# Expert rows fetched as quarter rows and turned on VectorE instead of on TensorE

## The chip, the cores and the metric

The kernel runs on one core of one Trainium2 chip. The metric is device time in microseconds of one execution. TensorE (PE), VectorE (DVE), ScalarE (ACT), GpSimd (POOL) and SyncE (SP) run their own instruction streams and meet at semaphores; SP and POOL issue the DMAs.

## The reference

One encoder layer on two groups of 1024 tokens with shared weights; all is fp32, D = 1024. The change lies in the last part, a mixture of 16 experts in which each expert chooses its tokens:

```python
aff = softmax(xf @ w_router)                  # per group, 1024 tokens x 16 experts
gate, idx = top_k(aff.T, cap)                 # cap = 2 * 1024 / 16 = 128 tokens for each expert
xe = xf[idx]
hid = silu(einsum('ecd,edf->ecf', xe, w_gate)) * einsum('ecd,edf->ecf', xe, w_up)
ye = einsum('ecf,efd->ecd', hid, w_down) * gate[..., None]
y = zeros_like(xf).at[idx].add(ye)
x = x + gate2 * rmsnorm(y, g_post_ffn)
```

## The kernel before, in words

A first part writes the normed rows to `h2` in HBM. `experts` then goes through the 16 experts, 128 rows in each of two groups (`GROUPS`), so three products of 2 x 128 rows with a 1024 x 1024 matrix for each: GATE, UP and DOWN. Precision is kept by splitting each fp32 operand into a high part (`*_hi`, type fp32r) and the remainder (`*_lo`): each product is three matrix multiplications, hi·hi, hi·lo and lo·hi.

A matrix arrives in four pieces (`NP`) of 256 rows, 1 MB each, through one ring of four places: SP loads a piece into `wf`, ACT writes `w_hi`, DVE subtracts to `w_lo`, PE multiplies. A place's next `w_hi` waits until PE is done with its piece (`piece_done`), its next load until `w_lo` is written. TensorE needs the row index of the weights on the partitions, and the same index of the x rows, so the x rows must be turned.

PE takes the matrices in the order UP(e), GATE(e+1), DOWN(e), UP(e+1), and so on. Between the halves of UP(e) it turns the gathered rows of expert e+1 (`turn_x`: 16 transposes of 128x128 from `xe` into PSUM), and between the halves of GATE(e+1) the hidden rows of expert e (`turn_h`). ACT and DVE take x out of PSUM as `x_hi` and `x_lo` (`turned_out`). GATE(e+1) starts only with `x_ready` set.

POOL fetches the rows by indirect DMA (`gather`: one DMA for each group, 128 rows of 4 KB by the indices in `index_c`) and adds the results to `y` in HBM (`scatter`, an accumulating indirect DMA for each group). Experts 0 to 7 run in a hardware loop, 8 to 15 are written out. From expert 9 on each expert also finishes up to four units of 128 output rows (`window`, two at a time): POOL loads rows of `y` and `x1` (`load_unit`), ACT squares, DVE takes the mean, POOL the root, DVE scales and adds (`result`), POOL stores. This is the final stage. In expert 13 units 16 to 19 are loaded, in 14 units 20 to 23, in 15 units 24 and 25 and the last expert's own rows. A scatter of expert e stands on POOL behind the units of its window.

Of the kernel before, what the change touches and what calls it, by code (L numbers as in the profile page):

```python
# [13 lines left out]
P = 128  # L14
# [2074 lines left out]
def experts(nc, io):  # L2089
# [25 lines left out]
    mats = [io[f"w_expert_{n}"].rearrange("e (q a p) n -> e q p a n", p=P, a=PIECE) for n in ("gate", "up", "down")]  # L2115
    with ExitStack() as ctx:
# [16 lines left out]
        idx_in = s.part([P, 2, GROUPS], U32)  # L2133
# [10 lines left out]
        x_hi = s.sb("x_hi", [P, 2, GROUPS, KC, P], F32R)  # L2144
        x_lo = s.sb("x_lo", [P, 2, GROUPS, KC, P], F32R)
# [20 lines left out]
        gathered = s.soft_sem("gathered")  # L2166
# [46 lines left out]
        def col(e, g):  # L2213
            return slice(g * EW + e, g * EW + e + 1)

        def is_last(e, n=1):
            return isinstance(e, int) and e >= NE - n
# [27 lines left out]
        def _(pool):  # L2245
            nc.gpsimd.memset(zero[:, :], 0.0)
            nc.gpsimd.memset(row0[:, :], float(SEQ + HALF))
            nc.gpsimd.memset(mhalf[:, :], -0.5)
            identity(nc, pool, ident)
# [13 lines left out]
            def gather(e, j, first=False):  # L2263

                if not first:
                    pool.wait_ge(x_turned, ONE + e * BK)
                if not isinstance(e, int):
                    nc.gpsimd.tensor_copy(idx_in[:, j, :], by_expert(index_c, e))
                    pool.drain()
                for g in range(GROUPS):  # L2270
                    at = index_c[:, col(e, g)] if isinstance(e, int) else idx_in[:, j, g:g + 1]
                    pool.indirect_dma_start(xe[:, g, :], None, io["h2"], bass.IndirectOffsetOnAxis(ap=at, axis=0)).then_inc(first_x[g] if first else gathered, 16)
                    if first and g == 0:
                        nc.gpsimd.memset(row0[:, :], 0.0).then_inc(first_begun, 1)
# [18 lines left out]
            gather(0, 0, True)  # L2293
# [38 lines left out]
            def body(e, j):  # L2332
                if not is_last(e, 2):
                    gather(e + 2, j)
                ns = window(e)
                if ns:
                    pool.wait_ge(added, (ZEROS + e * GROUPS) * 16)
                    for half in (ns[0:2], ns[2:4]):
                        for n in half:
                            load_unit(n)  # L2340
                        if is_last(e) and half:
                            pool.wait_ge(x_turned, ONE + (e + 1) * BK)
                            for g in range(GROUPS):
                                load_last(g)
# [15 lines left out]
        def _(act):  # L2360
# [8 lines left out]
            def turned_out(e, dst, turned, done, bs=range(BK)):  # L2369

                for b in bs:
                    act.wait_ge(turned, ONE + e * BK + b + 1)
                    bank = acc[:, dst[1], b, :].rearrange("p (k t) -> p k t", t=P)
                    nc.scalar.activation(dst[0][:, b // 2, b % 2 * 4:b % 2 * 4 + 4, :], bank, ACT.Copy).then_inc(done, 1)

# [39 lines left out]
            turned_out(0, (x_hi[:, 0], 0), x_turned, x_hi_ready)  # L2415
# [5 lines left out]
            def body(e, j):  # L2421
# [9 lines left out]
                else:  # L2431
                    split(e + 1, GATE, range(0, 2))
                    turned_out(e + 1, (x_hi[:, 1 - j], 1 - j), x_turned, x_hi_ready)
# [25 lines left out]
        def _(dve):  # L2459
# [27 lines left out]
            nc.vector.tensor_copy(gate_c[:, :], acc[:, 0, 0, 0:R]).then_inc(cols_ready, 1)  # L2487

# [5 lines left out]
            def turned_out(e, hi, lo, j, hi_ready, done, bs=range(BK)):  # L2494
                for b in bs:
                    dve.wait_ge(hi_ready, ONE + e * BK + b + 1)
                    part = lambda t: t[:, b // 2, b % 2 * 4:b % 2 * 4 + 4, :].rearrange("p k t -> p (k t)")
                    nc.vector.tensor_tensor(part(lo), acc[:, j, b, :], part(hi).bitcast(F32), ALU.subtract).then_inc(done, 1)  # L2498

# [38 lines left out]
            turned_out(0, x_hi[:, 0], x_lo[:, 0], 0, x_hi_ready, x_ready, range(0, 2))  # L2538
            split(0, GATE, range(2, NP))
            turned_out(0, x_hi[:, 0], x_lo[:, 0], 0, x_hi_ready, x_ready, range(2, BK))  # L2540
            split(0, UP)

            def body(e, j):
# [234 lines left out]
```

## Time and profile before

| what | us |
|---|---|
| median of three runs | 2404.55 (2403.05 to 2406.19) |
| profiled execution, first to last instruction | 2402.6 |
| PE busy in it | 2296.1 |

The span leaves out what lies before the first and after the last instruction; the median of the runs is 1.95 us above it, and no other time of the profiled execution is listed.

### The profile page before, as it was taken

To read this page: it belongs to the slowest core of one execution; us is meant where nothing else is said; L and a number is where in the kernel's file an instruction comes from. 1 tells how busy PE (TensorE), PEld (TensorE's weight loads), DVE (VectorE), ACT (ScalarE), POOL (GpSimd) and SP (SyncE) were. 2 spreads that over 40 slices of the span, in tenths; PEclk is the share of its full clock that TensorE was granted. 3 is DMA by queue.
4 is the path that set the end of the run, shared out by engine and by line. 5 is a ranking of instruction groups with operands and counts; after the bars stand their busy time and mean duration, and the time that the engine had idled before them with its cause. 6 is when DMAs were issued, how large, how long until landed. Compare 5 with 4: busy or idle time off the path is not lost. (4 is left out here: it accounts for less than half of the span.)

```text
span 2402.6 us, 35196 instructions
## 1 busy us (share of the span) xinstructions
PE 2296.1 (96%) x13583; PEld 1915.1 (80%) x13583; DVE 1208.7 (50%) x1881; ACT 1103.8 (46%) x1828; POOL 603.2 (25%) x676
## 2 busy tenths in 40 slices
PE   6999999999999999999947999999999999999997
PEld 4679989777899897667736888888888888888886
DVE  3222334554413346665566555544445556666655
ACT  4223444655433436665543444444444455555552
POOL 3004342443133324430021011111110122222434
PEclk9999999999999999999978999999999999999999
DMA  8835445658454459764547566666666678888785
GB/s 319 259 107 182 145 160 185 191 150 185 122 194 141 162 177 249 228 180 158 170 189 263 204 211 221 214 226 210 207 203 231 216 268 309 322 308 291 284 302 175
DMA packets 239040, 511.49 MB, mean 213 GB/s; under 512 B 36981, under 2 KB 128005, under 8 KB 235825
## 3 DMA queue, kind: packets, MB, share of 16 engines
q1 hardware_dynamic: 190960, 394.78, 49.0%
q0 software_dynamic: 47936, 114.77, 16.0%
q8 instruction: 93, 1.52, 0.3%
q14 instruction: 51, 0.41, 0.1%
HBM read 415.32 MB, written 93.69 MB: 212 GB/s over the span
## 5 line engine op out<-in xcount | busy, mean ns | idle before, releaser
L2492 DVE TENSOR_TENSOR moe_w_lo<-moe_wf,moe_w_hi 128x2048 fp32r<-128x2048 f32 x192 | 439.5, 2292 | 456.6 <-ACT moe_w_hi L2367 450.0
L2367 ACT ACTIVATE moe_w_hi<-moe_wf 128x2048 fp32r<-128x2048 f32 x192 | 367.8, 1916 | 551.4 <-PE moe_acc L2630 550.5
L2630 PE MATMUL moe_acc<-moe_w_hi,moe_x_hi 128*128 128x512 f32 x1024 | 401.7, 392 | 0.9 <-DVE moe_x_lo L2498 0.6
L2630 PE MATMUL moe_acc<-moe_w_hi,moe_x_lo 128*128 128x512 f32 x1024 | 398.9, 390 | 0.0
L2630 PE MATMUL moe_acc<-moe_w_lo,moe_x_hi 128*128 128x512 f32 x1024 | 398.4, 389 | 0.0
L2630 PEld LDWEIGHTS moe_acc<-moe_w_hi,moe_x_hi 128*128 128x128 f32 x1024 | 192.3, 188 | 40.7 <-DVE moe_x_lo L2498 0.8
L2630 PEld LDWEIGHTS moe_acc<-moe_w_hi,moe_x_lo 128*128 128x128 f32 x1024 | 192.2, 188 | 40.3
L2630 PEld LDWEIGHTS moe_acc<-moe_w_lo,moe_x_hi 128*128 128x128 f32 x1024 | 192.4, 188 | 38.9
L1793 PE MATMUL banks<-fr_w_hi,fr_h_hi 128*128 128x256 f32 x768 | 223.2, 291 | 0.0
L1793 PE MATMUL banks<-fr_w_lo,fr_h_hi 128*128 128x256 f32 x768 | 217.0, 283 | 0.0
L1793 PE MATMUL banks<-fr_w_hi,fr_h_lo 128*128 128x256 f32 x768 | 216.9, 282 | 0.0
L1784 PE MATMUL banks<-fr_h_hi,fr_w_hi 128*128 128x512 f32 x496 | 204.3, 412 | 1.9 <-DVE fr_h_lo L1381 1.1
L2630 PE MATMUL moe_acc<-moe_w_hi,moe_h_hi 128*128 128x512 f32 x512 | 199.3, 389 | 0.0
L2630 PE MATMUL moe_acc<-moe_w_hi,moe_h_lo 128*128 128x512 f32 x512 | 199.2, 389 | 0.0
L2630 PE MATMUL moe_acc<-moe_w_lo,moe_h_hi 128*128 128x512 f32 x512 | 199.2, 389 | 0.0
L1784 PE MATMUL banks<-fr_h_hi,fr_w_lo 128*128 128x512 f32 x496 | 194.2, 392 | 0.0
L1784 PE MATMUL banks<-fr_h_lo,fr_w_hi 128*128 128x512 f32 x496 | 193.7, 390 | 0.0
L1030 ACT ACTIVATE fr_stage<-banks 128x512 f32<-128x512 f32 (+1 forms) x114 | 67.3, 590 | 271.9 <-PE banks L1784 146.2
L1362 DVE TENSOR_TENSOR fr_w_lo<-fr_w_raw,fr_w_hi 128x1024 fp32r<-128x1024 f32 x56 | 73.6, 1316 | 208.3 <-ACT fr_w_hi L1018 208.3
L906 POOL DMA_DIRECT2D fr_v<-scratch_vov x224 | 156.5, 740 | 81.9 <-PE banks L1963 80.6
L1793 PEld LDWEIGHTS banks<-fr_w_hi,fr_h_hi 128*128 128x128 f32 x768 | 146.8, 191 | 4.9 <-issue 4.8
L1793 PEld LDWEIGHTS banks<-fr_w_lo,fr_h_hi 128*128 128x128 f32 x768 | 147.0, 191 | 0.1
(294 smaller groups left out, 4083.4 us busy)
## 6 DMA issues: line engine op xcount, KB each, us to landing
moe_wf<-in_w_expert_gate SPq DMA_DIRECT2D x64, 1024.0 KB, 4.9
moe_wf<-in_w_expert_up SPq DMA_DIRECT2D x64, 1024.0 KB, 4.9
moe_wf<-in_w_expert_down SPq DMA_DIRECT2D x64, 1024.0 KB, 5.8
fr_w_raw<-in_w_units SPq DMA_DIRECT2D x28, 1024.0 KB, 7.2
fr_bias<-in_na_bias SPq DMA_DIRECT2D x16, 1520.0 KB, 11.1
fr_a_w<-in_w_ada POOLq DMA_DIRECT2D x16, 1024.0 KB, 9.0
scratch_qk_t<-fr_stage SPq DMA_DIRECT2D x64, 256.0 KB, 2.5
scratch_vov<-fr_stage SPq DMA_DIRECT2D x96, 128.0 KB, 2.2
```

The lines of the kernel that those rows point to most:

```text
L906: pool.dma_start(v[j][p0:CHUNK, CH_AT[rb] + n, :], v_view[2, m, r0:r0 + k, cols_, :]).then_inc(nv_loaded[j], 16)
L1030: nc.scalar.activation(out, product, ACT.Copy).then_inc(evac_done, 1)
L1362: nc.vector.tensor_tensor(w_lo[:, h % 2, k, :], w_raw[:, h % 2, k, :], w_hi[:, h % 2, k, :].bitcast(F32), ALU.subtract).then_inc(w_lo_read ...
L1784: mm = nc.tensor.matmul(ps[:, b % 2, :], w[x1][:, slot, k, a * P:(a + 1) * P], h[x2][:, k, t * HALF:(t + 1) * HALF], start=start, stop=stop)
L1793: mm = nc.tensor.matmul(ps[:, b % 2, part * QW:(part + 1) * QW], h[x1][:, k, tile:tile + P], w[x2][:, slot, k, :], start=(k == 0 and i == ...
L2367: nc.scalar.activation(w_hi[:, q, :, :], wf[:, q, :, :], ACT.Copy).then_inc(w_hi_ready, 1)
L2492: nc.vector.tensor_tensor(w_lo[:, q, :, :], wf[:, q, :, :], w_hi[:, q, :, :].bitcast(F32), ALU.subtract).then_inc(w_lo_ready, 1)
L2630: mm = nc.tensor.matmul(acc[:, j, b, :], x[:, g, k, :], w[:, q, a, h * HALF:(h + 1) * HALF], start=(k == 0 and i == 0), stop=(k == KC - 1 ...
```

## The change

The rows of experts 1 to 15 are fetched as quarter rows: `h2` is viewed as rows of 256 values, and four indirect DMAs for each group bring quarter q of row 32t + r to partition 32q + r, place t. Their indices, four times the row number plus q, are made once at the start (`index_rep`, four more transposes on PE, `index_q`). DVE then turns each group with one instruction that transposes 32x32 blocks, reading every eighth value, into `x_raw`, which lies in the memory of `x_lo`. Partition p then holds the values 8p to 8p+7 of the rows, so the gate and up matrices are loaded with rows 8p + 2q and 8p + 2q + 1 on partition p: 8 KB in one run, 32 KB from one partition to the next, where before a piece was two 4 KB rows for each partition out of 1 MB in one run. ACT and DVE make `x_hi` and `x_lo` from SBUF, two instructions of 128x1024 each instead of four of 128x512. PE turns only the rows of expert 0, which come as whole rows, and now reads every eighth value of them. In the final stage the gather of a group stands behind two `load_unit`s and no longer ahead of the window.

The core of the diff (of the functions shown last, `turn_x` and `x_out` are those of DVE, and the last lines are those of `body` on PE):

```diff
+    by_rows = [io[f"w_expert_{n}"].rearrange("e (p q a) n -> e q p a n", p=P, a=PIECE) for n in ("gate", "up")]
+    mats = by_rows + [io["w_expert_down"].rearrange("e (q a p) n -> e q p a n", p=P, a=PIECE)]
+    h2_quarters = io["h2"].rearrange("t (q n) -> (t q) n", q=4)
...
+            def gather(e, j, gs=range(GROUPS)):
+                if isinstance(e, int) and e == 1:
+                    pool.wait_ge(first_turned, ONE + BK)
+                    pool.wait_ge(quarters_ready, 1)
+                else:
+                    pool.wait_ge(x_turned, ONE + (e - 1) * GROUPS)
...
+                for g in gs:
+                    for t in range(4):
+                        at = index_q[:, t, col(e, g)] if isinstance(e, int) else idx_in[:, j, t, g:g + 1]
+                        pool.indirect_dma_start(quarter_rows(g)[:, t, :], None, h2_quarters,
+                                                bass.IndirectOffsetOnAxis(ap=at, axis=0)).then_inc(gathered[g], 16)
...
             def body(e, j):
-                if not is_last(e, 2):
+                ns = window(e)
+                if not ns and not is_last(e, 2):
                     gather(e + 2, j)
-                ns = window(e)
                 if ns:
                     pool.wait_ge(added, (ZEROS + e * GROUPS) * 16)
-                    for half in (ns[0:2], ns[2:4]):
+                    for h, half in enumerate((ns[0:2], ns[2:4])):
                         for n in half:
                             load_unit(n)
+                        if not is_last(e, 2):
+                            gather(e + 2, j, range(h, h + 1))
...
             nc.vector.scalar_tensor_tensor(index_f[:, :], early[:, :], row0[:, :], late_f[:, ::-1], ALU.add, ALU.add).then_inc(top_ready, 1)
+            dve.drain()
+            each_slot = index_f[:, :].rearrange("r (t n) -> r t n", t=4).unsqueeze(2).to_broadcast([R, 4, 4, QT])
+            nc.vector.tensor_copy(index_rep[:, :, :, :], each_slot).then_inc(rep_ready, 1)
             dve.wait_ge(top_turned, ONE + 1)
...
+            def turn_x(e, j):
+                dve.wait_ge(piece_done, ONE + piece(e - 1, GATE, NP))
+                for g in range(GROUPS):
+                    dve.wait_ge(gathered[g], e * 64)
+                    columns = quarter_rows(g).rearrange("p t (c m) -> p t m c", m=KC)
+                    turned = x_raw[:, j, g, :, :].rearrange("p m (t r) -> p t m r", t=4)
+                    nc.vector.transpose(turned, columns).then_inc(x_turned, 1)
+            def x_out(e, j):
+                for g in range(GROUPS):
+                    dve.wait_ge(x_hi_ready, ONE + (e - 1) * GROUPS + g + 1)
+                    nc.vector.tensor_tensor(x_lo[:, j, g, :, :], x_raw[:, j, g, :, :], x_hi[:, j, g, :, :].bitcast(F32),
+                                            ALU.subtract).then_inc(x_ready, 1)
...
+                    turn_x(e + 1, 1 - j)
                     split(e + 1, GATE, range(0, 2))
-                    turned_out(e + 1, x_hi[:, 1 - j], x_lo[:, 1 - j], 1 - j, x_hi_ready, x_ready)
+                    x_out(e + 1, 1 - j)
...
-                    products(e, UP, j, x_hi[:, j], x_lo[:, j], range(1, 2))
-                    turn_x(e + 1, 1 - j)
-                    products(e, UP, j, x_hi[:, j], x_lo[:, j], second)
-                    pe.wait_ge(x_ready, ONE + e * BK + 2 * BK)
+                    products(e, UP, j, x_hi[:, j], x_lo[:, j], range(1, NP))
+                    pe.wait_ge(x_ready, ONE + (e + 1) * GROUPS)
+                    pe.wait_ge(ye_ready, ONE + e * GROUPS)
```

How the instructions move is seen at three places. On PE, in the middle of UP(14), there stood before (`moe_xe` are the gathered rows, `moe_parts` holds the identity):

```order
L2630 MATMUL moe_acc<-moe_w_lo,moe_x_hi 128x512
L2630 MATMUL moe_acc<-moe_w_hi,moe_x_lo 128x512
L2641 MATMUL moe_acc<-moe_parts,moe_xe 128x128 x16
L2630 MATMUL moe_acc<-moe_w_hi,moe_x_hi 128x512
L2630 MATMUL moe_acc<-moe_w_lo,moe_x_hi 128x512
```

and now:

```order
L2693 MATMUL moe_acc<-moe_w_lo,moe_x_hi 128x512
L2693 MATMUL moe_acc<-moe_w_hi,moe_x_lo 128x512
L2693 MATMUL moe_acc<-moe_w_hi,moe_x_hi 128x512
L2693 MATMUL moe_acc<-moe_w_lo,moe_x_hi 128x512
L2693 MATMUL moe_acc<-moe_w_hi,moe_x_lo 128x512
```

The 16 transposes are gone, here and in the 14 other experts. On DVE, from the last units of window 13 (`moe_fy`, `moe_fx`) to GATE(15), there stood before:

```order
L2520 SCALAR_TENSOR_TENSOR moe_fy<-moe_fy,moe_parts,moe_rows 128x1024
L2526 TENSOR_TENSOR moe_fx<-moe_fx,moe_fy 128x1024
L2492 TENSOR_TENSOR moe_w_lo<-moe_wf,moe_w_hi 128x2048 x4
L2498 TENSOR_TENSOR moe_x_lo<-moe_acc,moe_x_hi 128x512 x4
L2492 TENSOR_TENSOR moe_w_lo<-moe_wf,moe_w_hi 128x2048 x2
```

and now:

```order
L2578 SCALAR_TENSOR_TENSOR moe_fy<-moe_fy,moe_parts,moe_rows 128x1024
L2584 TENSOR_TENSOR moe_fx<-moe_fx,moe_fy 128x1024
L2535 TENSOR_TENSOR moe_w_lo<-moe_wf,moe_w_hi 128x2048 x2
L2550 STREAM_TRANSPOSE moe_x_raw<-moe_xe 128x4x8x32 x2
L2535 TENSOR_TENSOR moe_w_lo<-moe_wf,moe_w_hi 128x2048 x2
L2555 TENSOR_TENSOR moe_x_lo<-moe_x_raw,moe_x_hi 128x1024 x2
L2535 TENSOR_TENSOR moe_w_lo<-moe_wf,moe_w_hi 128x2048 x2
```

Two transposes stand between the last two pieces of UP(14) and the first two of GATE(15), and `x_lo` comes from SBUF. On POOL, window 13 read before, with the gather of expert 15 ahead of it:

```order
L2272 DMA moe_xe<-scratch_h,moe_parts 128x1024 x2
L2306 DMA moe_fy<-scratch_y,moe_parts 128x1024
L2307 DMA moe_fx<-scratch_x,moe_parts 128x1024
L2306 DMA moe_fy<-scratch_y,moe_parts 128x1024
L2307 DMA moe_fx<-scratch_x,moe_parts 128x1024
L2317 TENSOR_TENSOR moe_parts<-moe_parts 128x1 x2
L2330 DMA out<-moe_fx,moe_parts 2048x1024 x2
```

and now:

```order
L2334 DMA moe_fy<-scratch_y,moe_parts 128x1024
L2335 DMA moe_fx<-scratch_x,moe_parts 128x1024
L2334 DMA moe_fy<-scratch_y,moe_parts 128x1024
L2335 DMA moe_fx<-scratch_x,moe_parts 128x1024
L2301 DMA moe_xe<-scratch_h,moe_parts 128x256 x4
L2345 TENSOR_TENSOR moe_parts<-moe_parts 128x1 x2
L2358 DMA out<-moe_fx,moe_parts 2048x1024 x2
```

The four DMAs of a group stand between two units' loads and their roots, and the window's second half has another four in the same place.

## Rows read from the trace of the kernel before

**Rows 1.** The page: span, and busy time of each engine.

```profile
span 2402.6 us, 35196 instructions
PE 2296.1 (96%) x13583; PEld 1915.1 (80%) x13583; DVE 1208.7 (50%) x1881; ACT 1103.8 (46%) x1828; POOL 603.2 (25%) x676
```

**Rows 2.** Stretches: busy per engine, granted clock, DMA share, GB/s.

```profile
0.00:20.00 20.00, 4.43 (x21) 0.71 (x25) 2.99 (x6) 7.28 (x18) 6.33 (x15) 1.00 0.91 353
1526.00:1595.00 69.00, 69.00 (x322) 57.53 (x321) 34.69 (x24) 31.15 (x28) 9.86 (x8) 1.00 0.66 214
2008.00:2077.00 69.00, 69.00 (x323) 57.54 (x321) 44.73 (x36) 35.77 (x36) 15.13 (x20) 1.00 0.84 305
```

**Rows 3.** Chain of waits, expert 13: start, us, what.

```profile
2214.79 1.75 PE moe_acc L2641 x16
2216.54 21.81 PE moe_acc L2630 x96
2238.35 1.75 PE moe_acc L2641 x16
...
2283.64 1.75 PE moe_acc L2641 x16
```

**Rows 4.** PE's transposes of gathered rows, all of the run.

```profile
L2641 PE MATMUL moe_acc<-moe_parts,moe_xe x256: 270/273/329, 1282.7 to 2285.1; 128*128 128x128 f32 x128
```

**Rows 5.** Timeline of DVE, UP(13) and GATE(14).

```profile
2205.95 2.29 DVE L2492 TENSOR_TENSOR moe_w_lo<-moe_wf,moe_w_hi 128x2048 fp32r<-128x2048 f32 x1 [0.56 <-ACT moe_w_hi L2367]
2211.39 2.29 DVE L2492 TENSOR_TENSOR moe_w_lo<-moe_wf,moe_w_hi 128x2048 fp32r<-128x2048 f32 x1 [3.14 <-ACT moe_w_hi L2367]
...
2224.07 2.29 DVE L2492 TENSOR_TENSOR moe_w_lo<-moe_wf,moe_w_hi 128x2048 fp32r<-128x2048 f32 x1 [2.54 <-ACT moe_w_hi L2367]
```

**Rows 6.** Instructions on the unit rows: ns min/median/max; landing of their loads.

```profile
L2407 ACT ACTIVATE moe_zero<-moe_fy x26: 1060/1063/1067, 1959.6 to 2371.1; 128x1024 f32<-128x1024 f32 x26
...
L2526 DVE TENSOR_TENSOR moe_fx<-moe_fx,moe_fy x26: 1225/1226/1228, 1971.3 to 2379.3; 128x1024 f32<-128x1024 f32 x26
...
L2591 DVE TENSOR_TENSOR moe_fy<-moe_xe,moe_rows x2: 691/692/692, 2382.7 to 2388.1; 128x512 f32<-128x512 f32 x2
...
DMA to landing us min/median/max: 5.6/8.3/11.4
```

**Rows 7.** Landing of the weight pieces, all of the run.

```profile
DMA to landing us min/median/max: 4.8/5.0/13.8
```

**Rows 8.** DMA of 1389 to 1871 us: POOL's queue, packets, MB, share.

```profile
q0 software_dynamic: 4031, 14.67, 12.3%
```

**Rows 9.** Timeline of DVE and PE at the start of the experts.

```profile
1277.81 0.23 DVE L2486 CAST moe_parts<-moe_acc 128x64 uint32<-128x64 f32 x1 [0.43 <-PE moe_acc L2617]
1279.54 4.49 DVE L2492 TENSOR_TENSOR moe_w_lo<-moe_wf,moe_w_hi 128x2048 fp32r<-128x2048 f32 x2 [1.37 <-POOL moe_parts L2274]
1285.32 0.50 PE L2630 MATMUL moe_acc<-moe_w_hi,moe_x_hi 128*128 128x512 f32 x1 [0.59 <-DVE moe_x_lo L2498]
```

**Rows 10.** Timeline of POOL, windows 13 to 15.

```profile
2216.81 1.02 POOL L2272 DMA_INDIRECT moe_xe<-scratch_h,moe_parts  x1 [5.17 <-PE moe_acc L2641]
...
2224.97 2.20 POOL L2307 DMA_INDIRECT moe_fx<-scratch_x,moe_parts  x1 [0.30 <-issue]
...
2261.88 0.94 POOL L2307 DMA_INDIRECT moe_fx<-scratch_x,moe_parts  x1 [0.30 <-issue]
...
2269.59 1.52 POOL L2317 TENSOR_TENSOR moe_parts<-moe_parts 128x1 f32<-128x1 f32 x1 [2.66 <-DVE moe_parts L2512]
...
2277.84 2.53 POOL L2290 DMA_INDIRECT scratch_y<-moe_ye,moe_parts  x1 [0.30 <-issue]
...
2296.36 0.94 POOL L2306 DMA_INDIRECT moe_fy<-scratch_y,moe_parts  x1 [0.31 <-issue]
...
2389.11 0.57 POOL L2317 TENSOR_TENSOR moe_parts<-moe_parts 128x1 f32<-128x1 f32 x1 [1.04 <-DVE moe_parts L2597]
```

**Rows 11.** Timeline of ACT: the square of unit 21.

```profile
2305.08 1.06 ACT L2407 ACTIVATE moe_zero<-moe_fy 128x1024 f32<-128x1024 f32 x1
```

More of the change, by code:

```diff
@@ L2165, in experts @@
         gcol_ready = s.sem("gcol_ready")
-        gathered = s.soft_sem("gathered")
+        gathered = [s.soft_sem(f"gathered{g}") for g in range(GROUPS)]
+        first_turned, first_hi_ready, first_ready = (s.sem(f"first_{n}") for n in ("turned", "hi_ready", "ready"))
+        rep_ready, rep_turned, quarters_ready = (s.soft_sem(n) for n in ("rep_ready", "rep_turned", "quarters_ready"))
         x_turned = s.sem("x_turned")
@@ L2248, in _ @@
             nc.gpsimd.memset(mhalf[:, :], -0.5)
+            for q in range(4):
+                pool.drain()
+                nc.gpsimd.memset(quarter[q * QT:(q + 1) * QT, :], float(q))
+            pool.drain()
             identity(nc, pool, ident)
@@ L2261, in _, with gather_first @@
             by_expert = lambda t, e: t[:, :].rearrange("p (g e) -> p g e", g=GROUPS)[:, :, bass.ds(e, 1)].squeeze(2)
[L2263 to L2268, printed above, removed]
-                    pool.drain()
[L2270 to L2274, printed above, removed]
+            def gather_first():
+                for g in range(GROUPS):
+                    at = bass.IndirectOffsetOnAxis(ap=index_c[:, col(0, g)], axis=0)
+                    pool.indirect_dma_start(xe[:, g, :], None, io["h2"], at).then_inc(first_x[g], 16)
+                    if g == 0:
+                        nc.gpsimd.memset(row0[:, :], 0.0).then_inc(first_begun, 1)
+            def gather(e, j, gs=range(GROUPS)):
[4 more added lines that the diff above has]
+                    pool.wait_ge(x_turned, ONE + (e - 1) * GROUPS)
+                if not isinstance(e, int) and 0 in gs:
+                    by_quarter = index_q[:, :, :].rearrange("p t (g e) -> p t g e", g=GROUPS)
+                    nc.gpsimd.tensor_copy(idx_in[:, j, :, :], by_quarter[:, :, :, bass.ds(e, 1)].squeeze(3))
+                    pool.drain()
+                for g in gs:
[3 more added lines that the diff above has]
+                                                bass.IndirectOffsetOnAxis(ap=at, axis=0)).then_inc(gathered[g], 16)
             def scatter(e, j):
@@ L2537, in _ @@
             split(0, GATE, range(0, 2))
-            turned_out(0, x_hi[:, 0], x_lo[:, 0], 0, x_hi_ready, x_ready, range(0, 2))
+            turned_out(0, x_hi[:, 0], x_lo[:, 0], 0, first_hi_ready, first_ready, range(0, 2))
             split(0, GATE, range(2, NP))
-            turned_out(0, x_hi[:, 0], x_lo[:, 0], 0, x_hi_ready, x_ready, range(2, BK))
+            turned_out(0, x_hi[:, 0], x_lo[:, 0], 0, first_hi_ready, first_ready, range(2, BK))
             split(0, UP)
@@ L2617, in _ @@
             nc.tensor.transpose(acc[:, 0, 0, 0:R], gate[:, :], ident[0:R, 0:R]).then_inc(top_turned, 1)
+            pe.wait_ge(rep_ready, 1)
+            for t in range(4):
+                mm = nc.tensor.transpose(acc[:, 1, 0, t * R:(t + 1) * R], index_rep[:, t, :, :].rearrange("r q n -> r (q n)"), ident[0:R, 0:R])
+            mm.then_inc(rep_turned, 1)
             pe.wait_ge(cols_ready, ONE + 2)
@@ L2635, in products, with turn_first, turn_h @@
                         mm.then_inc(half_done, 1)
-            def turn(rows, j, done, bs=range(BK)):
+            def turn_first(g):
+                pe.wait_ge(first_x[g], 16)
+                columns = xe[:, g, :].rearrange("t (c m) -> t m c", m=KC)
+                for b in range(2 * g, 2 * g + 2):
+                    for k in range(4):
+                        mm = nc.tensor.transpose(acc[:, 0, b, k * P:(k + 1) * P], columns[:, b % 2 * 4 + k, :], ident[:, :])
+                    mm.then_inc(first_turned, 1)
+            def turn_h(e, j, bs=range(BK)):
+                pe.wait_ge(hid_ready, ONE + e * BK + bs[-1] + 1)
                 for b in bs:
```

50 lines of the change are left out of this document (29 added, 21 removed).

## The prediction

> **What bounds the kernel now.** I read the page first: PE is busy 2296.1 of 2402.6 us [rows 1]. As an average that says little of a stage, so I went to single stretches. In the hardware loop (1526 to 1595 us) and in the final stage (2008 to 2077) PE is busy 69.00 of 69.00 us at a granted clock of 1.00, the upper of its two levels, while DVE has 34.7 and 44.7 and the DMA engines 0.66 and 0.84 of the time [rows 2]. The reader should see that in the experts nothing but PE's own work sets the pace: what it is spared is won, as long as nobody else becomes late. The chain of waits says the same, since in an expert it is made of PE pieces alone: 21.81 us for 96 multiplications, and between them turns of 16 transposes that take 1.75 us each. From one turn of gathered rows to the next are 2283.64 - 2214.79 = 68.85 us [rows 3], so the rest of an expert is 68.85 - 2 x 1.75 = 65.35 us.
>
> **What is removed.** PE has 256 transposes of gathered rows [rows 4], 16 for each of 16 experts. The change leaves those of expert 0 and removes 15 turns of 1.75 us: 26.2 us. Nothing of it lies beside other PE work, since the chain runs through each turn.
>
> **What takes its place on DVE.** The trace has no transpose of DVE. The nearest row is an fp32 instruction over 128x1024, 1.23 us [rows 6]; as the read steps over eight values I take four times that, 4.9 us, as the other end, and nothing below 1.23, as one value a beat is what that row shows. I use 1.23, since the element count is the same. Where is the room? UP(13) began half a matrix, 10.9 us, ahead of the turn at 2214.79, at 2203.9. DVE finished the last piece of UP(13) at 2205.95 + 2.29 = 2208.24 and started the first of GATE(14) at 2211.39 [rows 5]. Two transposes at 1.23 end at 2210.7, in the gap. GATE(14) would now start a whole matrix after 2203.9, at 2225.7, and must find `x_lo`. With transposes of T each DVE runs through from 2208.24: 2T, two pieces at 2.29, two subtractions at 1.23, ready at 2215.3 + 2T. That is in time up to T = 5.2. ACT's two copies of x, 1.06 each [rows 6], lie beside that. So in the steady state I cost DVE and ACT at nothing; what hides them is DVE's gap of 3.15 us, and behind it the 10.4 us from 2215.3 to 2225.7. Beyond T = 5.2 each us costs two in each of 15 experts.
>
> A rule of the Trainium skill speaks against the read: SBUF — State Buffer, Specifications, says that memory lines are 16 bytes and that reads want two hits in a line for full rate. A step of eight fp32 values hits each line once. No run here shows such a read; at half rate, an estimate by that page, a transpose would take some 2.3 us, and the sum would be the same.
>
> **The quarter-row gather.** POOL now issues eight indirect DMAs for an expert, not two. One costs 0.94 us and 0.30 to the next, at best; one issued at 2224.97 took 2.20 [rows 10], while DVE's subtraction of a weight piece from 2224.07 ran until 2226.36 [rows 5]. In the loop POOL is busy 9.9 of 69 us [rows 2], and the rows are needed an expert later, so 8 x 2.50 = 20.0 us, by the slower row, cost nothing there. The Trainium skill explains the long one: in SBUF — State Buffer, the section on two separate sides, GpSimd waits out a DVE instruction with two SBUF inputs; these two rows agree, and the new subtractions from SBUF are two more of that kind.
>
> On the DMA engines a packet of POOL's queue took 0.123 x 16 x 482 / 4031 = 0.235 us [rows 8], for 3.6 KB. A 1 KB packet lies between a quarter of that, when the same bytes cost the same, and all of it. 768 more packets for an expert then cost nothing or 768 x 0.235 / 16 = 11.3 us of all engines. I take the lower end, as it goes by bytes. The weights with 8 KB runs 32 KB apart I cost at nothing: at 0 to 20 us the core moved 353 GB/s [rows 2] while it read mostly `w_ada`, 2048 of 6144 columns and so 8 KB runs 24 KB apart, and a piece has 21.8 - 2 x 2.29 = 17.2 us to land (a turn of the ring less DVE's step, and ACT's taken as no longer), against 5.0 at the median and 13.8 at most [rows 7].
>
> **The start.** DVE now copies 64x512 values ahead of the index cast at 1277.81, which waited 0.43 us for PE [rows 9]. By 0.69 us for 512 fp32 values [rows 6] and some 0.1 for the drain, the cast comes 0.35 us later, and with it the gather, DVE's start at 1279.54 and PE's at 1285.32. The four more transposes and the index arithmetic lie under the landing of the rows. PE's own 16 transposes of expert 0 read every eighth value: between no change and the 0.227 us that a 512-column multiplication takes (21.81 / 96), against 1.75 / 16 = 0.109, so 0 to 1.9 us. I take 0.5, nearer to no change, for the values read are as many.
>
> **The final stage** is where it can go wrong. POOL's scatter of expert 13 already followed without a wait at 2277.84 [rows 10]. In window 13 the second gather stands after the load that ends at 2262.82: four at 1.24 end at 2267.8, four at 2.50 at 2272.8, against a root at 2269.59. So the scatter slips by nothing to some 3 us. PE meanwhile comes 1.75 earlier in the next expert. The load of unit 21 left at 2296.36, lands 8.3 later at the median, at 2304.7 [rows 6], and was squared at 2305.08 [rows 11]: 0.4 to spare. ACT would then wait 1.75 - 0.4 = 1.4 us, and with the slip up to 4.4. The last root on POOL had 1.04 us of slack [rows 10], so 0.4 to 3.4 us reach the end, none if the load lands early. I take 1.0, near the lower end, as the first gathers mostly hide. Windows 9 to 12 I cost at nothing: a slip there has the experts behind it in which to be made up.
>
> **Sum.** In the profiled execution, 2402.6 - 26.2 + 0.35 + 0.5 + 1.0 = 2378.25 us of span. The median of the runs is 1.95 us above that span: 2380.2 us, 1.0% less.
>
> **Rivals.** First, the final stage's POOL chain becomes the end: four held DMAs and a landing of 11.4 [rows 6] instead of 8.3 make the loss there 3.4 + 3.1 = 6.5 instead of 1.0, so from 2383.5 to 2386. For it speaks the scatter without a wait, against it that ACT has often waited little. Second, small packets saturate the DMA: by the upper price 0.84 x 69 + 11.3 = 69.3 us of work for an expert of 67.1, so five experts with gathers in their windows lose 2.2 each, 11 in all: 2391. Against it, weights in longer runs can only help. Third, the gain is partly eaten by slow transposes of 5.2 to 6.1 us: 2380 to 2404. Fourth, and slower: DVE's transposes decide. From T = 5.2 + 26.2 / 30 = 6.1 us PE waits longer for `x_ready` than it waited for its own turn; at T = 7 it loses 1.8 x 30 = 54, and the time is 2380.2 + 54 = 2434. For it speaks that no row shows the instruction; against it that this is five times the nearest row. Fifth, the change does nothing: PE had other idle time behind each turn that now comes out. PE's 69.00 of 69.00 speaks against; the time would be 2404.
>
> **How the numbers follow.** Forecast 0.72, with its own range of 2377 to 2383.5 (the strided reads and the final stage at their lower and upper ends); first rival 0.12, second 0.05, third 0.03, fourth 0.05, fifth 0.03. The range for 8 in 10 takes in the forecast and the first rival, 2376.5 to 2388. A measurement of this kernel tells 0.2%, 4.8 us, from no change. Faster by more: 0.72 + 0.12 + 0.05 + 0.03 = 0.92; within: 0.03; slower: 0.05.
>
> **What the profile will show.** Right: turns of `moe_xe` on PE fall to 16, the distance between turns of `moe_hid` is 67.1 us, PE stays busy in whole stretches, DVE's transposes take 1.2 to 2.5 us. Wrong: PE idle ahead of GATE with `moe_x_lo` as the releaser (transposes or gathers late), or with `moe_w_lo` (weights late); a root or a square in windows 13 to 15 that waits for its load, with the last stores later against PE's last multiplication.

## The result, and the profile after

The changed kernel takes 2374.6 us (median of 4 runs, 2373.01 to 2377.05), against 2403.8 us for the kernel before on the same chip (4 runs, 2400.96 to 2406.19): a ratio of 0.988, 95% interval 0.9866 to 0.9894. It is 29.2 us faster where 23.6 to 24.4 were forecast, and lies 1.9 us under the range. The profiled execution took 2373.01 us.

The page of the kernel after, span and busy time of each engine, as [rows 1]:

```profile
span 2371.2 us, 34817 instructions
PE 2267.5 (96%) x13347; PEld 1890.4 (80%) x13347; DVE 1265.4 (53%) x1883; ACT 1102.7 (47%) x1798; POOL 743.5 (31%) x770
```

PE lost 28.6 us of work; DVE gained 57 and POOL 140. Two stretches of one expert each, in the hardware loop and in the final stage, with columns as in [rows 2]:

```profile
1496.00:1563.00 67.00, 67.00 (x305) 55.75 (x305) 38.59 (x24) 31.10 (x26) 17.55 (x13) 1.00 0.67 219
2009.00:2076.00 67.00, 67.00 (x305) 55.77 (x304) 48.61 (x36) 35.72 (x34) 25.39 (x27) 1.00 0.87 314
```

PE has no gap in either and runs at the upper clock, so the expert is still PE's and shorter by what PE was spared. The chain of waits of the kernel after, in the loop and the final stage (start, us, what), which answers to [rows 3]:

```profile
1808.22 1.75 PE moe_acc L2713 x16
1809.96 65.30 PE moe_acc L2693 x288
1875.27 1.75 PE moe_acc L2713 x16
...
2212.34 32.67 PE moe_acc L2693 x144
```

Between the turns of `moe_hid` all 288 multiplications now stand in one piece: 1875.27 - 1808.22 = 67.05 us for an expert, against 68.85. From 2245 us on the chain leaves PE for the units' loads and stores of the last windows, as that of the kernel before does from 2307 on: near the end two chains run side by side. PE waits for neither of them here (its one wait from 1290 us on is 0.3 us, for ACT's `moe_hid`).

What became of the transposes, in the views of single lines (ns min/median/max):

```profile
L2705 PE MATMUL moe_acc<-moe_parts,moe_xe x16: 272/273/377, 1279.7 to 1288.8; 128*128 128x128 f32 x16
```

```profile
L2550 DVE STREAM_TRANSPOSE moe_x_raw<-moe_xe x30: 2103/2140/2223, 1310.2 to 2253.9; 128x1024 f32<-128x1024 f32 x30
```

PE keeps 16, for expert 0. DVE has 30, at 2.14 us where the sum took 1.23. They stand in DVE's timeline in the middle of an expert like this:

```profile
2180.00 2.29 DVE L2535 TENSOR_TENSOR moe_w_lo<-moe_wf,moe_w_hi 128x2048 fp32r<-128x2048 f32 x1 [0.55 <-ACT moe_w_hi L2397]
2182.21 4.21 DVE L2550 STREAM_TRANSPOSE moe_x_raw<-moe_xe 128x1024 f32<-128x1024 f32 x2
2186.35 2.25 DVE L2535 TENSOR_TENSOR moe_w_lo<-moe_wf,moe_w_hi 128x2048 fp32r<-128x2048 f32 x1
2190.88 2.29 DVE L2535 TENSOR_TENSOR moe_w_lo<-moe_wf,moe_w_hi 128x2048 fp32r<-128x2048 f32 x1 [2.29 <-ACT moe_w_hi L2397]
```

The gap of 3.15 us in front of GATE [rows 5] is filled, and one of 2.29 us follows a piece later, in which DVE waits for ACT as it did before.

To see where the time went, I cut each profiled execution at three marks on PE: the last transpose of the router in the front part, which the change does not touch; the first turn of `moe_hid`; and the first of expert 15's two turns. PE's timeline of before and of after (the x7 of the last row is what lay in the window asked for; the turn has 8):

```profile
1236.21 0.37 PE L1897 MATMUL banks<-fr_ident,fr_aff 128*16 128x128 f32 x1 [1.96 <-DVE fr_aff L1481]
...
1343.18 1.91 PE L2641 MATMUL moe_acc<-moe_parts,moe_hid 128*128 128x128 f32 x16
...
2358.05 1.04 PE L2641 MATMUL moe_acc<-moe_parts,moe_hid 128*128 128x128 f32 x8
```

```profile
1233.89 0.27 PE L1897 MATMUL banks<-fr_ident,fr_aff 128*16 128x128 f32 x1 [1.97 <-DVE fr_aff L1481]
...
1338.60 1.91 PE L2713 MATMUL moe_acc<-moe_parts,moe_hid 128*128 128x128 f32 x16
...
2328.24 0.93 PE L2713 MATMUL moe_acc<-moe_parts,moe_hid 128*128 128x128 f32 x7
```

The differences of these starts, and of the same marks in the other profiles (us):

| kernel | front | to first turn | to expert 15's turn | to the end | span |
|---|---|---|---|---|---|
| before | 1236.21 | 106.97 | 1014.87 | 44.55 | 2402.6 |
| before, second profile | 1239.74 | 106.76 | 1015.07 | 44.53 | 2406.1 |
| weights alone | 1236.32 | 106.79 | 1015.63 | 44.56 | 2403.3 |
| after | 1233.89 | 104.71 | 989.64 | 42.96 | 2371.2 |
| after, second profile | 1235.85 | 104.85 | 991.29 | 43.01 | 2375.0 |
| after, PE's turns put back | 1234.65 | 106.59 | 1015.16 | 43.01 | 2399.4 |
| after, gathers early | 1235.29 | 105.07 | 989.63 | 42.91 | 2372.9 |

The reader should see three things. The two middle columns hold the gain: 2.26 + 25.23 = 27.5 us in the first profile. The front part, which the change does not touch, differs by 3.5 us between two profiles of the kernel before, and 2.3 of the first comparison's 31.4 us of span lie in it. The last column is 1.5 to 1.6 us shorter in every kernel with the changed gathers, which the prediction did not have.

### The profile page after: what moved, and what is told of

It is laid out like the page before. It is cut to its first block and busy times, and to the rows that moved or that the text cites. A ratio compares the mean times of both kernels' runs of the same rounds, so it can differ in the third digit from the quotient of the medians.

```text
span 2371.2 us, 34817 instructions
## 1 busy us (share of the span) xinstructions
PE 2267.5 (96%) x13347; PEld 1890.4 (80%) x13347; DVE 1265.4 (53%) x1883; ACT 1102.7 (47%) x1798; POOL 743.5 (31%) x770
## 5 line engine op out<-in xcount | busy, mean ns | idle before, releaser
L2301 POOL DMA_INDIRECT moe_xe<-scratch_h,moe_parts x120 | 187.5, 1562 | 85.9 <-issue 76.3
```

Of the source, the lines that this page charges most:

```text
L2301: pool.indirect_dma_start(quarter_rows(g)[:, t, :], None, h2_quarters, bass.IndirectOffsetOnAxis(ap=at, axis=0)).then_inc(gathered[g], 16)
```

## The experiments

**The changed kernel again**, unaltered.

> The changed kernel once more, unaltered, to see whether the missing 2.5 us are the change's or the run's. By the measured terms (15 turns of 1.78 us gone, 0.1 to 0.2 us lost at the start, nothing in the final stage) it should be 26.5 us below the kernel before; it was measured at 29.2. Theory A (the front part, which the change does not touch, and the landing of the last store differ from run to run): the difference of these runs lies anywhere from 25 to 29 us, and in the new profile the last PE instruction of the front part stands within 1 us of 1236.2 as often as of 1233.9. Theory B (the change itself makes the front part shorter, because the first gate weights are fetched in longer runs there): the front part ends near 1233.9 again and the difference is 29 us again.

Measured: 2376.1 us (4 runs, 2372.48 to 2376.79) against 2402.87 (21 runs of before, 2401.22 to 2406.08), ratio 0.988 (0.9865 to 0.9895). The difference is 26.8 us, within theory A's 25 to 29, and the front part ended at 1235.85, so it does not end near 1233.9 each time as theory B has it. This profile also shows what the first did not, a wait of PE in the last windows (the waits of PE from 2200 us on: total, times, longest):

```profile
PE moe_acc L2693 <- DVE moe_w_lo L2535: 1.4, 1, 1.4
```

**The weights alone**: the kernel before, its gate and up weights as neighbouring rows, PE's turns reading every eighth value.

```
-    mats = [io[f"w_expert_{n}"].rearrange("e (q a p) n -> e q p a n", p=P, a=PIECE) for n in ("gate", "up", "down")]
+    by_rows = [io[f"w_expert_{n}"].rearrange("e (p q a) n -> e q p a n", p=P, a=PIECE) for n in ("gate", "up")]
+    mats = by_rows + [io["w_expert_down"].rearrange("e (q a p) n -> e q p a n", p=P, a=PIECE)]
...
-                        mm = nc.tensor.transpose(acc[:, j, b, k * P:(k + 1) * P], rows[:, b // 2, c * P:(c + 1) * P], ident[:, :])
+                        part = rows[:, b // 2, :].rearrange("t (c m) -> t m c", m=KC)[:, c, :] if rows is xe else rows[:, b // 2, c * P:(c + 1) * P]
+                        mm = nc.tensor.transpose(acc[:, j, b, k * P:(k + 1) * P], part, ident[:, :])
```

> The kernel before with the weights part of the change alone: gate and up weights as neighbouring rows, and all 256 turns of gathered rows still on PE, reading every eighth value. My prediction's step (weights 0, strided PE turns dear or not): 16 turns in each expert at 0.109 us when the stride costs nothing, so 2403.8; at the upper bound of the prediction, 0.227 us a transpose, +1.9 us in each of 16 experts, 2434. From the 8 transposes of the first expert in the changed kernel (1.16 us for 8 instead of 1.09) I expect +0.14 us for an expert, 2 us in all: 2406. Theory B (the longer runs of the weights shorten the front part by 2.3 us): 2403.5, with the front part ending near 1233.9 in the profile.

Measured: 2402.85 us (11 runs), ratio 0.9998 (0.9989 to 1.0007); the front part ended at 1236.32. That is not the 2406 that I expected: a strided transpose on PE costs next to nothing, since all 256 have the median of before [rows 4] within a nanosecond. Their line in this kernel:

```profile
L2643 PE MATMUL moe_acc<-moe_parts,moe_xe x256: 272/274/302, 1282.5 to 2285.6; 128*128 128x128 f32 x128
```

The weights' longer runs are worth nothing that these runs can tell, an interval of -2.6 to +1.7 us around the time of the kernel before. Of theory B's 2.3 us in the front part nothing is seen here, though a smaller gain there is not excluded: over all profiles it ends at 1233.58 to 1236.32 in the nine kernels with these weights and at 1233.96 to 1239.74 in the five without, which overlap.

**PE's turns put back** as idle work, everything else of the change kept.

```
-                    products(e, UP, j, x_hi[:, j], x_lo[:, j], range(1, NP))
-                    pe.wait_ge(x_ready, ONE + (e + 1) * GROUPS)
+                    products(e, UP, j, x_hi[:, j], x_lo[:, j], range(1, 2))
                     pe.wait_ge(ye_ready, ONE + e * GROUPS)
+                    for b in range(BK):
+                        for k in range(4):
+                            nc.tensor.transpose(acc[:, 1 - j, b, k * P:(k + 1) * P], ident[:, :], ident[:, :])
+                    products(e, UP, j, x_hi[:, j], x_lo[:, j], second)
+                    pe.wait_ge(x_ready, ONE + (e + 1) * GROUPS)
```

> The changed kernel with 16 idle transposes of the identity matrix on PE in the middle of each UP of experts 0 to 14, into a bank that is free, so that PE has its old work again while everything else of the change stays. The theory of the prediction (all that is won is PE's own 1.75 us in each of 15 experts): +26.2 to +26.8 us against the changed kernel, which leaves it at 2401 to 2401.5, some 2.5 us below the kernel before. Rival (part of the gain comes from the weights, the gathers or the order of DVE, by 3 us or more): it stays under 2399. Theory A (the 2.5 us are run-to-run): 2401 to 2404.

Measured: 2402.39 us (11 runs, 2399.73 to 2405.03), ratio to before 0.9994 (0.9985 to 1.0003), 26.3 us above the changed kernel of the same chip. The gain is PE's 15 turns, as forecast, and the two middle columns of the table are those of before again, to 0.4 us. The 1.5 us at the end stay.

**The kernel before again**, for a second profile.

> The kernel before once more, for a second profile. Theory A (the front part's length differs from run to run): its last PE instruction of the front part stands anywhere from 1233.5 to 1236.5. Theory B (the change makes the front part shorter): within 0.5 us of 1236.2 again.

Measured: 2407.9 us, one run, the front part ending at 1239.74, outside what either theory said: its spread is larger than I had allowed, and nothing of it is the change's.

**DVE's transposes with a unit step.**

```
-                    columns = quarter_rows(g).rearrange("p t (c m) -> p t m c", m=KC)
+                    columns = quarter_rows(g).rearrange("p t (m c) -> p t m c", m=KC)
```

> The changed kernel, whose DVE transposes read 32 neighbouring values a row instead of every eighth; the rows of x then no longer stand in the order of the weight rows, so this one part of the result is left wrong. The changed kernel's transposes took 2.14 us each for 128x1024 fp32, against my 1.23. Theory S (the step of eight values halves the rate): 1.1 to 1.3 us each now. Rival (the transpose itself runs at half of the rate of a subtraction, whatever the step): 2.1 us again. By both the time stays within 1.5 us of the changed kernel, since DVE's time lies behind PE's.

Measured: 2374.61 us (4 runs, 2373.29 to 2379.85), ratio to before 0.9881 (0.9866 to 0.9896), and the line of the transposes in this kernel:

```profile
L2550 DVE STREAM_TRANSPOSE moe_x_raw<-moe_xe x30: 1201/1220/1240, 1310.8 to 2253.6; 128x1024 f32<-128x1024 f32 x30
```

Theory S holds: 1.22 us without the step, 2.14 with it. The Trainium skill's rule of lines of 16 bytes (SBUF — State Buffer, Specifications), from which the prediction estimated 2.3, agrees: the step makes the read 1.75 times as long, not quite twice. That the kernel's time does not move shows the step's price to be hidden.

**DVE's transposes twice and three times** (each repetition writes the same again).

```
-                    nc.vector.transpose(turned, columns).then_inc(x_turned, 1)
+                    for again in range(3):
+                        t = nc.vector.transpose(turned, columns)
+                        if again < 2:
+                            dve.drain()
+                    t.then_inc(x_turned, 1)
```

> The changed kernel with each of DVE's transposes done twice in a row, with the same result. With 2.14 us each and some 0.1 for the drain between, the turn of a group takes 4.4 us. The prediction's step on room (DVE is in time up to T = 5.2): no change, within 1.5 us of the changed kernel, PE still busy all of an expert. Rival (the room was less than worked out, so that the measured gain was near its edge): over 5 us slower, PE waiting for x_lo.

Measured: 2376.04 us (4 runs, 2372.74 to 2383.58), ratio to before 0.9878 (0.9863 to 0.9893): no change in the median, as the step on room has it. But one of the four runs is 7 us higher, and it is the profiled one: its PE waited 4.9 us once in the last windows for a weight piece of DVE, and 2.2 us once for `x_lo`. In the other experts it waited for neither.

> The changed kernel with each of DVE's transposes done three times in a row: 3 x 2.14 + 2 x 0.1 = 6.6 us for a group. The prediction's step on room: beyond T = 5.2 each us costs two in each of 15 experts, so (6.6 - 5.2) x 30 = 42 us slower than the changed kernel, slower than the kernel before, and PE waits 2.8 us for x_lo ahead of each GATE. Rival (there is more room than worked out, since DVE starts its transposes earlier or ACT's copy overlaps): under 20 us slower. Second rival (DVE falls behind further in UP's and DOWN's pieces too): over 60 us slower.

Measured: 2438.66 us (4 runs, 2436.05 to 2440.03), ratio to before 1.0145 (1.013 to 1.0161), 62.6 us above the changed kernel. Six transposes in DVE's timeline, PE's waits over the whole run, and three stretches around one such wait (columns as in [rows 2]):

```profile
1593.86 13.12 DVE L2551 STREAM_TRANSPOSE moe_x_raw<-moe_xe 128x1024 f32<-128x1024 f32 x6
```

```profile
PE moe_acc L2697 <- DVE moe_x_lo L2559: 39.6, 15, 6.2
```

```profile
1612.00:1615.00 3.00, 1.13 (x4) 0.96 (x5) 3.00 (x3) 1.36 (x1) 2.39 (x3) 0.91 1.02 414
1615.00:1618.00 3.00, 3.00 (x9) 2.35 (x8) 3.00 (x3) 0.00 (x0) 2.69 (x2) 0.52 0.83 284
1618.00:1621.00 3.00, 3.00 (x15) 2.48 (x14) 2.41 (x5) 0.00 (x0) 2.39 (x3) 1.00 1.00 406
```

The waits are the forecast's: T is 13.12 / 2 = 6.56, so 2 x (6.56 - 5.2) x 15 = 41 us, and 39.6 were waited, 14 times 2.3 to 2.5 and once 6.2. The profiled execution took 2436.05 us, 61 more than the changed kernel's 2375.1 (the median of its eight runs). The other 21 us come behind the waits: after the one ahead of 1615, the granted clock was near the lower of its two levels (0.52, 1.2 GHz being 0.50), and in three microseconds PE did 9 matrix instructions instead of 15. What that costs can be read from PE's first product behind three waits in a row:

```profile
1401.31 0.49 PE L2697 MATMUL moe_acc<-moe_w_hi,moe_x_hi 128*128 128x512 f32 x1 [2.35 <-DVE moe_x_lo L2559]
...
1472.73 0.49 PE L2697 MATMUL moe_acc<-moe_w_hi,moe_x_hi 128*128 128x512 f32 x1 [2.46 <-DVE moe_x_lo L2559]
...
1542.46 0.55 PE L2697 MATMUL moe_acc<-moe_w_hi,moe_x_hi 128*128 128x512 f32 x1 [2.35 <-DVE moe_x_lo L2559]
```

From the first to the second are 71.42 us, with a fall of the clock in between, and from the second to the third 69.73, without one: 1.7 us for a fall. The clock did not fall behind every wait. Over stretches of 71 us, one wait in each, its mean is 0.98 or less in 12 and 1.00 in three, although PE had waited as long there; why it stayed up is open. Eleven falls at 1.7 are 19 us, and behind the wait of 6.2 it stayed low for longer (a mean of 0.95). My step had no term for that. The first rival (more room) falls; the second got the size right, but not for its reason, since PE waited for no weight piece.

**Both gathers ahead of a window's loads**, as the kernel before has them.

```
-                if not ns and not is_last(e, 2):
+                if not is_last(e, 2):
                     gather(e + 2, j)
...
-                        if not is_last(e, 2):
-                            gather(e + 2, j, range(h, h + 1))
```

> The changed kernel with both gathers of an expert put ahead of the window's loads in the final stage, as the kernel before has them, instead of one behind each pair of loads. The eight DMAs take POOL some 10 us by the rows (1.24 to 2.5 each) in windows 9 to 13, so the first loads of a window leave some 10 us later and the second ones some 5. Theory P (the chain of POOL and the loads in the last windows has no more than some 3 us to spare, as I worked out for unit 21): ACT's squares wait for their loads, and the time is 3 to 15 us more than that of the changed kernel. Rival (loads and squares have more room than I gave them, which is why the final stage cost nothing): within 2 us of the changed kernel.

Measured: 2405.86 us (11 runs, 2401.49 to 2411.11), ratio to before 1.001 (1.0001 to 1.0019): the whole gain is gone, twice as much as theory P allowed at most. POOL's timeline in the first of these windows, and PE's waits over the run:

```profile
1989.91 7.30 POOL L2301 DMA_INDIRECT moe_xe<-scratch_h,moe_parts  x1 [2.90 <-DVE moe_x_raw L2548]
...
2007.67 2.63 POOL L2301 DMA_INDIRECT moe_xe<-scratch_h,moe_parts  x1 [0.30 <-issue]
2010.30 0.62 POOL L2330 DMA_DIRECT2D moe_fy<-scratch_y  x1
```

```profile
PE moe_acc L2691 <- DVE moe_h_lo L2539: 14.5, 4, 5.9
PE moe_acc L2691 <- DVE moe_w_lo L2533: 5.7, 1, 5.7
PE moe_acc L2691 <- DVE moe_x_lo L2553: 1.1, 1, 1.1
```

From the end of the scatter's issue at 1987.0 the loads wait until 2010.3: 2.9 us for DVE's transposes, which now release the rows, then 20.4 us for eight DMAs. In the kernel after, the loads of the same window leave 8.3 us behind the scatter:

```profile
1982.89 1.59 POOL L2318 DMA_INDIRECT scratch_y<-moe_ye,moe_parts  x1 [0.30 <-issue]
1992.81 0.61 POOL L2330 DMA_DIRECT2D moe_fy<-scratch_y  x1 [8.33 <-DMA scratch_y<-moe_ye,moe_parts]
```

So ACT's square of the unit, which stands ahead of a piece of DOWN's weights in ACT's order, waits for its load, and behind it come that piece and `h_lo`. ACT's timeline with the gathers ahead:

```profile
2016.45 1.06 ACT L2441 ACTIVATE moe_zero<-moe_fy 128x1024 f32<-128x1024 f32 x1 [9.29 <-DMA moe_fy<-scratch_y]
```

PE waits 21.3 us in all, and behind the first wait, at 2026.7, it ran near the lower clock again:

```profile
2021.00:2027.00 6.00, 2.52 (x11) 1.79 (x11) 5.00 (x6) 6.00 (x7) 0.00 (x0) 0.89 0.29 89
2027.00:2033.00 6.00, 6.00 (x16) 4.65 (x17) 5.85 (x5) 2.46 (x5) 1.14 (x2) 0.54 0.44 176
```

**Both gathers in the first half of a window**, the second one behind the roots.

```
-                        if not is_last(e, 2):
-                            gather(e + 2, j, range(h, h + 1))
+                        if not is_last(e, 2) and h == 0:
+                            gather(e + 2, j, range(0, 1))
...
                         for n in half:
                             root(n)
+                        if not is_last(e, 2) and h == 0:
+                            gather(e + 2, j, range(1, 2))
```

> The changed kernel with the second gather of a window put into its first half, behind the two roots and ahead of the stores, where POOL stood idle for 9.4 us in window 13, so that the second half of a window holds no gather. In four profiles of kernels with the changed order of gathers PE waited 0, 1.4 and 1.6 us in the last window for a weight piece that DVE reached late behind a late load, and 4.9 us with doubled transposes. Theory P (that wait is the gather's, which holds up root and stores of the second half, and with them the scatter and the next loads): it is gone, and the median is 0.5 to 1.5 us below the changed kernel's 2375 to 2376. Rival (the wait is the loads' landing, whenever they leave, or the stores of the first half are now late): within 0.5 us of it, or above.

Measured: 2374.32 us (4 runs, 2373.27 to 2374.81), ratio to before 0.988 (0.9863 to 0.9896); PE waits nowhere in the last windows of its profile. The eight runs of the changed kernel in the two comparisons have a median of 2375.1, so this is 0.7 us less, which agrees with theory P, but is no more than two medians of one kernel differ by: inconclusive. It is the fastest median I have, not a proven improvement.

**Where the code lies.** The 1.6 us at the end fall in two places. One is the time from POOL's last root to DVE's use of it: 2390.13 - 2389.11 = 1.02 in before, 0.67 after. The other is what follows the last store. DVE's and POOL's last rows in the kernel before, whose root is in [rows 10]:

```profile
2390.13 1.28 DVE L2603 SCALAR_TENSOR_TENSOR moe_ye<-moe_fy,moe_parts,moe_ye 128x1024 f32<-128x1024 f32 x1 [1.12 <-POOL moe_parts L2317]
2391.70 1.01 POOL L2330 DMA_INDIRECT out<-moe_ye,moe_parts  x1 [2.02 <-DVE moe_ye L2603]
```

The root and the same two in the kernel after:

```profile
2359.30 0.57 POOL L2345 TENSOR_TENSOR moe_parts<-moe_parts 128x1 f32<-128x1 f32 x1 [0.69 <-DVE moe_parts L2656]
2359.97 1.28 DVE L2662 SCALAR_TENSOR_TENSOR moe_ye<-moe_fy,moe_parts,moe_ye 128x1024 f32<-128x1024 f32 x1 [0.76 <-POOL moe_parts L2345]
2361.54 1.01 POOL L2358 DMA_INDIRECT out<-moe_ye,moe_parts  x1 [1.67 <-DVE moe_ye L2662]
```

From that store to the end are 10.9 us in before and 9.66 after, although its last packet is on its way some 3 us after the issue in both. Three variants of the kernel before only move code, by idle instructions ahead of the top-k (for POOL as shown; for DVE likewise):

```
+            for _ in range(64):
+                pool.drain()
             for r in range(ROUNDS):
                 pool.wait_ge(round_done, r + 1)
```

> The kernel before with 64 drains of POOL ahead of the top-k, so that all code of POOL behind them lies 64 instructions further on. In the three profiles of kernels with the order of before's POOL the last root stood 1.02 us ahead of DVE's use of it, and the last store was issued 10.9 us ahead of the end; in three with the changed POOL code it was 0.67 and 9.7, 1.6 us less in all, and the last fetch of instructions came at another place. Theory C (the 1.6 us are a matter of where the code lies, not of what the change does): 0.67 and 9.7, or some third pair, here. Rival (they follow from the gathers or transposes): 1.02 and 10.9 again. The time itself may be some us longer for the drains.

> The kernel before with 64 drains of DVE ahead of the top-k, so that DVE's code behind them lies 64 instructions further on. Theory C for DVE's code: the last root stands 0.67 ahead of DVE's use of it, and the last store 9.7 ahead of the end, or some third pair. Rival (POOL's code, or nothing of code, sets them): 1.02 and 10.9 again. The time itself may be some 4 to 6 us longer for the drains, which lie on the path ahead of the top-k.

> The kernel before with idle instructions on all five engines ahead of the top-k (57 drains on POOL, 22 on DVE, 241 on ACT, 18 on SP, 108 more idle transposes on PE), so that the last instruction of each engine stands at the same place of a block of 256 instructions as in the changed kernel. Theory C (the 1.2 us that the program's end is shorter behind the last store come from where the code lies): the last store is issued 9.6 to 9.7 us ahead of the end, as in every kernel with the changed gathers, and the fetch of instructions stands behind it. Rival (they come from something else of the change): 10.8 to 10.9, as in before. The time itself may be some us longer for the drains.

Measured, one run each, 2408.2, 2408.66 and 2414.61 us with the idle instructions in them. From the last store to the end: 10.83, 10.9 and 11.11 us. From the root to DVE: 1.03, then in the variant that moves DVE's code

```profile
2393.74 0.57 POOL L2317 TENSOR_TENSOR moe_parts<-moe_parts 128x1 f32<-128x1 f32 x1 [1.05 <-DVE moe_parts L2599]
2396.00 1.01 POOL L2330 DMA_INDIRECT out<-moe_ye,moe_parts  x1 [1.68 <-DVE moe_ye L2605]
```

```profile
2394.43 1.28 DVE L2605 SCALAR_TENSOR_TENSOR moe_ye<-moe_fy,moe_parts,moe_ye 128x1024 f32<-128x1024 f32 x1 [0.77 <-POOL moe_parts L2317]
```

0.69, and 0.67 with all engines moved. So a shift of DVE's code alone takes the first 0.35 us away: they are a matter of where that code lies. The other 1.24 us are not shown to be: none of the three shifts brought 9.7, and theory C's forecast for the third was missed. They stay open.

## Why the forecast was right in direction and short in size

**The removed turns, -26.2:** right, the size a little low. An expert is 1.80 us shorter (25.23 over 14 experts), not 1.75; the turn also cost its neighbours a few hundredths. Over 15 that is 27.0.

**DVE's transposes, nothing up to T = 5.2:** T was 2.14, not 1.23, and the doubled, tripled and unit-step variants show the room and its edge where the working put them: 6.56 less half of the usual wait of some 2.4 us gives 5.4. Beyond the edge the price was too low, since the clock fell behind most of the waits: at T = 6.56 the time was already 2438.66, where the fourth rival has 2434 at T = 7.

**The quarter-row DMAs, by bytes:** right that they cost nothing, but not for the reason given. All packets, and POOL's queue as in [rows 8], from 1389 to 1838 us in the kernel after:

```profile
DMA packets 19839, 99.29 MB, mean 221 GB/s; under 512 B 2416, under 2 KB 2416, under 8 KB 13027
q0 software_dynamic: 4416, 13.64, 12.2%
```

No packet lies between 512 B and 2 KB, so the profile has none of 1 KB, although the rows are fetched in pieces of that size: the 768 more packets for an expert never came. In a stretch of one expert POOL's queue has 672 (1500 to 1567 us) against 577 before (1526 to 1594.85), for 2.10 MB in both, and those that came to it are under 512 B. A KB cost 0.122 x 16 x 449 / 4416 / 3.09 = 0.064 us as before (0.235 for 3.64 KB). So the second rival falls, for want of its packets, and PE's 67.00 of 67.00 at a DMA share of 0.87 says the same; what a packet of 1 KB costs is not shown.

**The weights' runs, nothing:** right as far as the kernel with the weights alone can tell.

**The start, +0.85:** too high, as nearly nothing of it came. DVE's timeline in the kernel after:

```profile
1274.07 0.34 DVE L2520 SCALAR_TENSOR_TENSOR moe_parts<-moe_parts 64x128 f32<-64x128 f32 x1
1274.51 0.42 DVE L2523 COPY moe_parts<-moe_parts 64x512 f32<-64x512 f32 x1
1274.85 0.23 DVE L2525 CAST moe_parts<-moe_acc 128x64 uint32<-128x64 f32 x1
```

The index copy took 0.42 us, not 0.69, and lies wholly in the wait for PE: the cast starts 0.44 us behind the instruction ahead of the copy, where it started 0.43 behind it before [rows 9]. From the cast to PE's first product are 1282.48 - 1274.85 = 7.63 us, against 1285.32 - 1277.81 = 7.51 [rows 9], so the strided turns of expert 0 and all else cost 0.1. From the front's mark to the first turn of `moe_hid`, with the 1.8 us of the removed turn added back, are 106.5 and 106.65 us, against 106.97 and 106.76 in the two profiles of before: -0.1 to -0.5, where profiles of one kernel differ by 0.1 to 0.2.

**The final stage, +1.0:** of the right size, but not in each run and not at the unit worked out. ACT's squares of unit 21 in the first and the second profile, and of unit 23 in the second:

```profile
2276.51 1.06 ACT L2443 ACTIVATE moe_zero<-moe_fy 128x1024 f32<-128x1024 f32 x1 [1.07 <-DMA moe_fy<-scratch_y,moe_parts]
```

```profile
2280.63 1.06 ACT L2443 ACTIVATE moe_zero<-moe_fy 128x1024 f32<-128x1024 f32 x1 [3.10 <-DMA moe_fy<-scratch_y,moe_parts]
...
2312.39 1.06 ACT L2443 ACTIVATE moe_zero<-moe_fy 128x1024 f32<-128x1024 f32 x1 [4.79 <-DMA moe_fy<-scratch_y,moe_parts]
```

ACT waits for unit 21 about as forecast (1.4 to 4.4), where it did not before [rows 11], but PE lost nothing by it. The second profile's 1.4 us came at unit 23, whose load had waited 3.39 us for a store to land: DVE reached the weight piece behind it late. There ACT waits in the kernel before too, 4.48 us, and PE did not. What kept it small is where the gathers stand; in before's order it would have been the whole gain, which the prediction passed over with "the first gathers mostly hide".

**The step that failed** is the sum's three small terms, +1.85 us in all, with the range built on them. The mechanism, PE's turns taken off a chain that PE alone sets, was right. Measured on the profiles, the start is some -0.25, the final stage 0 to +1.4, and the end of the program, which had no term, -1.6. With the turns at -27.0 that makes 2402.6 - 27.0 - 0.25 - 1.6 + (0 to 1.4) = 2373.8 to 2375.2 us of span, 2375.6 to 2377 as a time by its own gap of 1.8; 2374.6 and 2376.1 were measured, and the runs of either kernel spread over 4 to 5 us. I had also taken 2404.55, a median of three, for the kernel before, which in the 21 runs beside the repeat is 2402.87; from there the same terms give 2374.0 to 2375.4, against 2375.1 for the eight runs of the changed kernel.

The range could not make up for it. Its two terms at their least and most give 2380.2 - 0.5 - 1.0 = 2378.7 and 2380.2 + 1.4 + 2.4 = 2384.0, not quite the 2377 and 2383.5 that were written, and it held the front part, the end and the kernel before fixed. Of the miss, the 1.24 us behind the last store have no cause shown, and neither has the spread of the front part.

## What to carry to other kernels

Where one engine is busy 100% of a stage at its upper clock, count the instructions taken off it and multiply: that term was right to 3%, and everything put on the other engines was free as long as their own gap (here some 5.2 us for each transpose) lasted. What decides then is the order on the queue that got the new work: eight DMAs ahead of a stage's loads cost 30 us over its windows, while in two groups behind them they cost nothing to 1.4. A range should be as wide as the scatter of the parts that the change does not touch, which a second profile of the kernel before shows.

## What was not expected of the hardware

A wait of PE can cost more than itself. Behind 12 of the 15 waits of the tripled transposes, and behind the first wait of the kernel with the gathers ahead, the granted clock was near the lower level, and the whole cost a third to a half as much again: 39.6 us of waits went with 61 us of time, 21.3 with 28.7 (the profiled executions, 2436.05 and 2403.75, against 2375.1).

An indirect DMA on POOL took 7.30 us where 0.94 is usual. It was issued at 1989.91, and DVE's timeline in that kernel shows no gap between instructions on SBUF with two inputs:

```profile
1989.51 4.51 DVE L2533 TENSOR_TENSOR moe_w_lo<-moe_wf,moe_w_hi 128x2048 fp32r<-128x2048 f32 x2
1993.88 2.41 DVE L2553 TENSOR_TENSOR moe_x_lo<-moe_x_raw,moe_x_hi 128x1024 fp32r<-128x1024 f32 x2
```

The Trainium skill (SBUF — State Buffer, two separate sides) has a GpSimd instruction that reads SBUF wait out one such instruction; here the DMA, which takes its row numbers from SBUF, ended 0.9 us behind the last of four in a row. I take it for the same lock, which no run isolated.
